# Masks and tables made on the chip, own tokens added by TensorE, and a weight loaded in fifteen pieces

## The chip, the cores and the metric

The kernel runs on the 8 cores of one Trainium2 chip. Each core has five engines with their own instruction streams: TensorE (PE), VectorE (DVE), ScalarE (ACT), GpSimd (POOL) and the sync engine (SP), which here issues all DMA transfers. They meet through semaphores. The metric is the device time in microseconds of the slowest core. Before the change it is 254.49 us, the median of two runs (254.11 and 254.87).

## What is computed

One transformer block on 512 tokens of width 1024, in 32-bit floats. A wide projection `w_in` feeds three branches: a gated linear recurrence, a sparse attention that keeps the 128 best keys of each token, and a cross-attention to 256 memory rows. Their gated sum goes through `w_out`, the tokens are added, and an MLP with squared ReLU follows. Cut to what matters here:

```python
def dsa_mix(...):
    q_idx = rope(jnp.einsum('btc,chd->bthd', c_q, w_qidx), pos)
    causal = key_pos[None, :] <= tpos[:, None]
    score = jnp.where(causal[None], score, -jnp.inf)
    _, idx = lax.top_k(score, topk)
    ...
    return jnp.einsum('bthc,hcv->bthv', o_lat, w_uv).reshape(B, T, DSA_WIDTH)

def reference(...):
        xn = rmsnorm(h, attn_norm_w[l])
        proj = xn @ w_in[l]
        ...
        merged = (gates[:, :, 0] * (o_a @ w_br_hgrn[l])
                  + gates[:, :, 1] * (o_b @ w_br_dsa[l])
                  + gates[:, :, 2] * (o_c @ w_br_mem[l]))
        h = h + merged @ w_out[l]
        m = rmsnorm(h, mlp_norm_w[l])
        h = h + jnp.square(jax.nn.relu(m @ w_mlp_up[l])) @ w_mlp_down[l]
    return rmsnorm(h, final_norm_w)
```

## The kernel before

Each core computes 64 tokens of its own (`Q`), and nothing is exchanged between cores: a core gets all tokens before its own as well, for keys and values. So every core streams the whole set of weights from memory, 79 MB, through a ring of buffers in SBUF.

`PE_ORDER` at the top is the program: a list of steps, in the order in which TensorE takes them. A step has 0 to 4 weight units of 1024 KB (some are smaller). The sync engine issues the transfers in the same order from its loop over `UNITS`; before each it waits until the last user of the slot is through (`used(sp, before[n])`, L510 is the transfer). There are nine ring slots (`SLOTS`), and twelve more places that become free on the way. `slot_of` is worked out when the program is built: each unit gets the place that is free first.

The program has two parts. Up to about 140 us come the steps whose result must be precise: `hf`, `sm`, `hv`, `km`, `vm` multiply split operands, three matmuls for one (L659 to L661). A split weight has a high part `w_hi` made by ScalarE (L1085) and a low part `w_lo` made by POOL (L570). The tokens `x` are split in the same way at the start, by ScalarE (`x_hi`, L1099) and VectorE (`x_lo`, L1318; `w_lo` of the first weight is L1314). Among them lie the plain steps such as `gate` and `hqg`. Then come the attentions, the `br` steps, `out`, and the MLP (`up` L678, `down` L1051, its last group L1043), all of plain 32-bit matmuls on 64 rows of tokens, of which two run side by side on the two halves of the columns.

Besides the stream, SP loads small tensors at fixed places of its loop: `cst` (an identity of 128x128, for transposes), `row`, `rk` (rotary tables of all keys), `rq` (rotary tables of the own tokens), `causal` (a mask of 64x512, which ScalarE copies to the other 64 partitions), `uk` and `uv` (two weights of the sparse attention), `lmask` (masks of the recurrence, 64x448, copied likewise) and `xo` (the own tokens, added to the result of `out` at L1558). `xo`, `xsum` and `causal` share one buffer, so SP waits for `bias_made` before it loads `xo`. `final_row` comes last.

`uv` is read in `sparse_out` (L736), inside the step `("br", 2)`. `out` runs by halves of its columns (`packed_by_halves`, L696): first all four units for the left half, then for the right one. `ahead` and `WITHIN` put small transposes (L708) between its units.

The end of the program: after the last `down` unit VectorE adds (L1574), ScalarE squares, TensorE sums over the columns (L1008), POOL takes the root (L574), both scale, and SP stores (L550).

Of the kernel before, what the change touches and what calls it, by code (L numbers as in the profile page):

```python
# [17 lines left out]
CORES = 8  # L18
# [31 lines left out]
N_COLS = V_HG + H  # L50
# [40 lines left out]
SLOTS = 9  # L91
# [120 lines left out]
def hybrid_block(nc, x, xown, mem, stream, w_uk, wuv, const, rope_k, rope_q, levmask, mask, cols, rows, final_rows, out):  # L212
# [26 lines left out]
    lmask = place("lmask", [P, (NL + 1) * Q], RK_AT)  # L239
# [9 lines left out]
    xq = place("xq", [P, KT, Q])  # L249
    XS_AT = region(16384)  # L250
# [47 lines left out]
    XO_AT = region(N * 4)  # L298
    xo = place("xo", [P, N], XO_AT)
    xsum = place("xsum", [P, T], XO_AT)  # L300
    causal = place("causal", [P, T], XO_AT)
    RELU_AT = region(4096)
    relu = place("relu", [P, 2, T], RELU_AT)
    w_hi += [place("w_hi4", [P, UNIT // 2], RELU_AT, r32)]
# [7 lines left out]
    res = place("res", [P, N], WORK_AT)  # L312
    x_rb = place("x_rb", [P, T], BIAS_AT)
# [98 lines left out]
    with ctx:  # L412
        bank = [ctx.enter_context(nc.psum_tensor(f"bank{n}", [P, N], f32)) for n in range(BANKS)]

        def sem(name):
# [11 lines left out]
        first_half_in, last_half_in, mem_in, ident_in, first_in, rows_in, rq_in, masks_in, uk_in, uv_in, xo_in, final_in = (  # L427
            sem("first_half_in"), sem("last_half_in"), sem("mem_in"), sem("ident_in"), sem("first_in"), sem("rows_in"), sem("rq_in"),
            sem("masks_in"), sem("uk_in"), sem("uv_in"), sem("xo_in"), sem("final_in"))
# [16 lines left out]
        merged_ready, h_squared, fold_made, causal_made, lmask_in, lmask_made, v_odd_made, bias_made = (  # L446
            sem("merged_ready"), sem("h_squared"), sem("fold_made"), sem("causal_made"), sem("lmask_in"), sem("lmask_made"),
            sem("v_odd_made"), sem("bias_made"))
# [39 lines left out]
        def bank_of(key):  # L488
            return bank[TURN[key][0]]
# [8 lines left out]
        def _(sp):  # L498
# [20 lines left out]
            for n in range(1, len(UNITS)):  # L519
# [3 lines left out]
                if step == ("sm", 1, 0):  # L523
                    sp.dma_start(ident, const).then_inc(ident_in, 16)
# [30 lines left out]
        def _(pool):  # L555
# [28 lines left out]

            link(pool.memset(minus_half, -0.5))
# [27 lines left out]
            pool.wait_ge(ident_in, 16)  # L613
# [7 lines left out]
        def _(pe):  # L621
# [60 lines left out]
            def packed_by_halves(step, lhs, ready=(), ahead={}):  # L682

                units, hw = UNITS_OF[step[0]], N // 2
                for right, key in enumerate(step + (side,) for side in SIDES):
                    free(key)
                    for n in range(units):
# [5 lines left out]
                        for kk in range(2):  # L693
                            for side in range(2):
                                ws = (kk * 2 + side) * N + right * hw
                                last = pe.matmul(bank_of(key)[side * Q:(side + 1) * Q, 0:hw], lhs(2 * n + kk), w[:, ws:ws + hw],  # L696
                                                 start=n == 0 and kk == 0, stop=n == units - 1 and kk == 1)
# [31 lines left out]
            def sparse_out():  # L729

                taken(pe, ("pv",))
                pe.wait_ge(uv_in, 16)
# [15 lines left out]
            for step in PE_ORDER:  # L748
# [19 lines left out]
                elif name == "rs":  # L768

                    pe.wait_ge(ident_in, 16)  # L770
# [219 lines left out]
                elif name == "out":  # L990
                    packed_by_halves(step, lambda kk: of_rows(mgT, kk), {0: ("mgT", "left"), 2: ("mgT", "right")},
# [745 lines left out]
```

## Time and profile before

| | |
|---|---|
| median of two runs | 254.49 us |
| the profiled execution | 253.54 us |
| its span, slowest core (5) | 251.7 us |
| spans of the 8 cores | 248.9 to 251.7 us |
| TensorE busy | 232.1 us, 92% |
| VectorE, ScalarE, POOL busy | 117.1, 89.8, 62.5 us |
| DMA queue of SP | 79.43 MB, 93.8% of 16 engines |
| TensorE's granted clock | 0.993 to 0.998 |

The span is the time from the first to the last instruction of a core; the execution's own time has some 1.8 us around it. The profile is of the slowest core. "Busy" for TensorE counts time in which a matmul is in its pipeline. The share of a DMA queue is the time that its packets took, over the span of 16 engines. In a timeline each row is a run of equal instructions of one engine: its start, the time that it covers, the engine, the line, the operation and how many; at the end, in brackets, how long the engine was idle before and what ended that.

### The profile page before, as it was taken

The numbers are of one execution on the slowest core, as the hardware profiler recorded it, in microseconds if no ns is written. First come the engines' busy times: TensorE is split into PE (matmuls) and PEld (weight loads), VectorE is DVE, ScalarE is ACT, GpSimd is POOL, SyncE is SP. The second block draws the span as 40 slices with busy tenths as digits, with TensorE's granted clock in tenths as the row PEclk, the third lists the DMA queues.
The fourth block names the chain that finished last, engine by engine and source line by source line (L and its number), as shares of the span: only waits on it lengthen the run. The fifth ranks groups of instructions, "written<-read, shape, count | busy, mean of one in ns | idle before, by whom it ended". The sixth has DMA issues, their size and how long they took to land.

```text
span 251.7 us, 3621 instructions; the slowest of 8 cores (248.9 to 251.7 us)
## 1 busy us (share of the span) xinstructions
PE 232.1 (92%) x1451; PEld 144.5 (57%) x1451; DVE 117.1 (47%) x215; ACT 89.8 (36%) x169; POOL 62.5 (25%) x50
## 2 busy tenths in 40 slices
PE   0899999999999999999989998999999999997681
PEld 0678596674566564677978554845433335564351
DVE  1689322567999999999942028432200000000012
ACT  4595349338519430577126025611100011000001
POOL 0006389323802930082719500000000000000000
PEclk9999999999999999999999999999999999999998
DMA  5999999999999999999999999999999999999911
GB/s 136 295 344 331 341 317 334 331 333 353 324 332 355 325 329 338 350 332 323 344 320 362 333 310 328 337 350 324 354 338 347 342 341 332 335 358 338 323 74 44
DMA packets 13285, 79.66 MB, mean 316 GB/s; under 512 B 1874, under 2 KB 2194, under 8 KB 4692
## 3 DMA queue, kind: packets, MB, share of 16 engines
q1 hardware_dynamic: 13268, 79.43, 93.8%
q8 instruction: 12, 0.20, 0.3%
q14 instruction: 5, 0.04, 0.1%
HBM read 79.16 MB, written 0.26 MB: 315 GB/s over the span
## 4 chain that ended last, share of the span: by engine, by line
PE 49%; issue 43%; POOL 3%; DMA 2%; ACT 1%; SPq 0%; DVE 0%; POOLq 0%; ACTq 0%
PE bank L678 13%; PE bank L659 10%; PE bank L660 9%; PE bank L661 9%; POOL w_lo L570 3%; PE bank L708 2%; DMA xr<-in_x 2%; PE bank L931 1%; PE bank L830 1%; PE bank L850 1%; PE bank L920 1%; PE bank L745 1%; ACT w_hi L1085 0%; DVE x_lo L1318 0%; ACT x_hi L1099 0%
## 5 line engine op out<-in xcount | busy, mean ns | idle before, releaser
L570 POOL TENSOR_TENSOR w_lo<-slot,w_hi 128x1024 fp32r<-128x1024 f32 (+1 forms) x17 | 42.5, 2516 | 57.3 <-ACT w_hi L1085 57.2
L678 PE MATMUL bank<-slot,xq 128*64 128x512 f32 (+1 forms) x160 | 33.3, 556 | 0.0
L574 POOL TENSOR_TENSOR stat<-stat 128x2 f32<-128x2 f32 (+3 forms) x5 | 4.8, 957 | 107.9 <-DVE stat L1581 106.1
L678 PE MATMUL bank<-slot,hT 128*64 128x512 f32 x128 | 28.5, 595 | 0.0
L1574 DVE SCALAR_TENSOR_TENSOR h<-bank,stat,h 128x256 f32<-128x256 f32 x2 | 1.0, 483 | 57.3 <-PE bank L1043 57.3
L1051 PE MATMUL bank<-slot,uT 128*64 128x256 f32 x192 | 21.6, 381 | 2.1 <-DMA slot<-in_stream 2.1
L1085 ACT ACTIVATE w_hi<-slot 128x1024 fp32r<-128x1024 f32 (+1 forms) x18 | 18.3, 1045 | 13.7 <-DMA slot<-in_stream 9.6
L659 PE MATMUL bank<-w_hi,x_hi 128*128 128x512 f32 (+2 forms) x64 | 23.0, 360 | 0.0
L660 PE MATMUL bank<-w_lo,x_hi 128*128 128x512 f32 (+2 forms) x64 | 22.5, 351 | 0.0
L661 PE MATMUL bank<-w_hi,x_lo 128*128 128x512 f32 (+2 forms) x64 | 22.4, 351 | 0.0
L659 PE MATMUL bank<-x_hi,w_hi 128*128 128x512 f32 x32 | 13.7, 429 | 7.5 <-DVE x_lo L1318 7.5
L678 PEld LDWEIGHTS bank<-slot,xq 128*64 128x64 f32 x160 | 10.5, 136 | 16.1 <-issue 14.6
L1051 PEld LDWEIGHTS bank<-slot,uT 128*64 128x64 f32 x192 | 13.4, 137 | 9.7 <-DMA slot<-in_stream 3.0
L678 PEld LDWEIGHTS bank<-slot,hT 128*64 128x64 f32 x128 | 8.8, 137 | 16.1 <-issue 15.9
L659 PEld LDWEIGHTS bank<-w_hi,x_hi 128*128 128x128 f32 x64 | 12.1, 188 | 4.0 <-issue 2.4
L660 PE MATMUL bank<-x_lo,w_hi 128*128 128x512 f32 x32 | 13.2, 412 | 0.0
L661 PE MATMUL bank<-x_hi,w_lo 128*128 128x512 f32 x32 | 13.1, 410 | 0.0
L661 PEld LDWEIGHTS bank<-w_hi,x_lo 128*128 128x128 f32 x64 | 12.0, 188 | 1.7
L660 PEld LDWEIGHTS bank<-w_lo,x_hi 128*128 128x128 f32 x64 | 12.0, 188 | 1.6
L659 PEld LDWEIGHTS bank<-x_hi,w_hi 128*128 128x128 f32 x32 | 6.4, 200 | 10.2 <-DVE x_lo L1318 7.9
L1262 ACT ACTIVATE u<-bank 128x512 f32<-128x512 f32 x4 | 2.4, 598 | 25.8 <-PE bank L678 25.8
L1443 DVE MAX8 stat<-work 128x8 f32<-128x512 f32 x16 | 11.1, 697 | 0.6
(271 smaller groups left out, 397.3 us busy)
## 6 DMA issues: line engine op xcount, KB each, us to landing
slot<-in_stream SPq DMA_DIRECT2D x66, 1024.0 KB, 18.5
xr<-in_x SPq DMA_DIRECT2D x3, 512.0 KB, 9.3
slot<-in_stream SPq DMA_DIRECT2D x3, 512.0 KB, 28.3
slot<-in_stream SPq DMA_DIRECT2D x2, 640.0 KB, 24.4
memr<-in_mem SPq DMA_DIRECT2D x1, 1024.0 KB, 25.5
slot<-in_stream SPq DMA_DIRECT2D x2, 488.0 KB, 11.4
slot<-in_stream SPq DMA_DIRECT2D x1, 976.0 KB, 18.8
slot<-in_stream SPq DMA_DIRECT2D x2, 256.0 KB, 4.8
```

What stands on the lines that cost most here:

```text
L570: pool.tensor_tensor(lo, whole, hi.bitcast(f32), ALU.subtract).then_inc(split_done, 1)
L574: return pool.tensor_tensor(rs, ms, minus_half[:, 0:rs.shape[-1]], ALU.pow)
L659: pe.matmul(out_ap, l_hi, r_hi, start=first, stop=False)
L660: pe.matmul(out_ap, l_hi, r_lo, start=False, stop=False)
L661: return pe.matmul(out_ap, l_lo, r_hi, start=False, stop=last)
L678: last = pe.matmul(bank_of(key)[side * Q:(side + 1) * Q, at:at + width], lhs(n * ks + kk), w[:, ws:ws + width], start=kx == 0, stop=kx == ...
L708: last = pe.transpose(bank_of(key)[0:width, n * rows_:(n + 1) * rows_], src, ident[0:rows_, 0:rows_])
L745: last = pe.matmul(bank_of(key)[:, t:t + 1], squares[:, t * P:(t + 1) * P], one, start=True, stop=True)
L830: last = pe.matmul(bank_of(key)[side * Q:(side + 1) * Q, 0:width], cqT[:, n, :], w[:, ws:ws + width], start=n == 0, stop=n == 1)
L1051: last = pe.matmul(bank_of(key)[side * Q:(side + 1) * Q, 0:hw], of_rows(uT[:, g, :], 2 * n + kk), w[:, ws:ws + hw], start=g == 0 and n == ...
L1085: act.activation(hi, whole, ACT.Copy).then_inc(hi_made, 1)
L1443: link(dve.max(m8, work[:]))
```

## The change

- The identity, the causal mask and the masks of the recurrence are no longer loaded. POOL writes a row that counts from 0 to 511 (`iota`, into `count_up`), and VectorE compares it with 15 new columns of `col`: six instructions at its start, between the differences of the lower bounds and the first `w_lo`. `cols` grows from 39 to 54 columns for them.
- `rq` is copied by ScalarE out of `rk`, whose first 64 rows hold the same angles.
- `xo` is gone. ScalarE copies the own tokens (`x_own`, still turned, straight from `xr`) after the squares, and TensorE adds them to the bank of `out` by eight matmuls with the identity (`own_tokens`), four at the head of each half. VectorE then only copies the bank to `h1`.
- `uv` is loaded by fifteen transfers of 2, 3, ..., 15 and 9 rows (`UV_ROWS`), 128 rows together.
- The ring has 10 slots in place of 9. SP's waits for `bias_made` and for the bank of `ms` go with the transfers that they guarded.
- `x_own`, `causal` and `lmask` have buffers of their own, and the program is built with `dynamic_dma_scratch_size=1024`.

```diff
-SLOTS = 9
+SLOTS = 10
+UV_ROWS = tuple(range(2, 16)) + (9,)
...
-                if step == ("sm", 1, 0):
-                    sp.dma_start(ident, const).then_inc(ident_in, 16)
...
-                    sp.dma_start(rq[:], rope_q).then_inc(rq_in, 16)
-                if step == ("hv", 0, 0):
-                    full(sp, ("ms",))
-                    sp.dma_start(causal[0:Q, :], mask).then_inc(masks_in, 16)
...
-                    sp.dma_start(uv[:], wuv).then_inc(uv_in, 16)
-                    sp.dma_start(lmask[0:Q, :], levmask).then_inc(lmask_in, 16)
-                if at == 0 and step == ("out",):
-
-                    sp.wait_ge(bias_made, 1)
-                    sp.dma_start(xo[:], xown).then_inc(xo_in, 16)
+                    at_row = 0
+                    for count in UV_ROWS:
+                        rs_ = slice(at_row, at_row + count)
+                        sp.dma_start(uv[rs_, :], wuv[rs_, :]).then_inc(uv_in, 16)
+                        at_row += count
...
+            pool.iota(count_up[:], [[1, T]], base=0, channel_multiplier=0, allow_small_or_imprecise_dtypes=True).then_inc(
+                counted_up, 1)
...
+            def own_tokens(key, right):
+
+                for kk in range(right * HP, KT, 4):
+                    for n in range(HP):
+                        side, c = kk // 4, n * P
+                        pe.matmul(bank_of(key)[side * Q:(side + 1) * Q, c:c + P], x_own[:, kk + n, :], ident, start=n == 0,
+                                  stop=False)
+
...
-                pe.wait_ge(uv_in, 16)
+                pe.wait_ge(uv_in, 16 * len(UV_ROWS))
...
+            act.activation(x_own[:], xr[:, :, 0:Q], ACT.Copy).then_inc(x_own_made, 1)
...
+            act.wait_ge(rows_in, 32)
+            for side in range(2):
+                act.activation(rq[side * Q:(side + 1) * Q, :], rk[0:Q, 0, :], ACT.Copy).then_inc(rq_made, 1)
...
-            act.wait_ge(masks_in, 16)
-            act.activation(causal[Q:P, :], causal[0:Q, :], ACT.Copy).then_inc(causal_made, 1)
...
-            act.wait_ge(lmask_in, 16)
-            act.activation(lmask[Q:P, :], lmask[0:Q, :], ACT.Copy).then_inc(lmask_made, 1)
...
+            dve.wait_ge(counted_up, 1)
+            column = lambda at: col[:, at:at + 1]
+            own_count = count_up[:, 0:Q]
+            dve.tensor_scalar(ident, count_up[:, 0:P], column(V_ROW), None, ALU.is_equal).then_inc(ident_made, 1)
+            dve.tensor_tensor(steps[:], own_count.unsqueeze(1).to_broadcast([P, 2 * NL, Q]),
+                              col[:, V_LEVELS:V_LEVELS + 2 * NL].unsqueeze(2).to_broadcast([P, 2 * NL, Q]),
+                              ALU.is_ge).then_inc(steps_made, 1)
...
-                dve.wait_ge(xo_in, 16)
-                take(dve.tensor_tensor(h1[:, cs], xo[:, cs], bank_of(key)[:, 0:N // 2], ALU.add), key)
+                take(dve.tensor_copy(h1[:, cs], bank_of(key)[:, 0:N // 2]), key)
```

VectorE's first rows, of the program before (`stat` holds small statistics, `col` the columns, `cst` the identity and its fold):

```order
L1298 TENSOR_TENSOR stat<-col,stat 128x4
L1314 TENSOR_TENSOR w_lo_187<-slot_165,w_hi_51 128x512
L1318 SCALAR_TENSOR_TENSOR x_lo<-xr,col,x_hi 128x512 x2
L1314 TENSOR_TENSOR w_lo_187<-slot_165,w_hi_51 128x512
L1318 SCALAR_TENSOR_TENSOR x_lo<-xr,col,x_hi 128x512 x2
```

The same place now:

```order
L1309 TENSOR_TENSOR stat<-col,stat 128x4
L1314 TENSOR_SCALAR cst<-count_up,col 128x128
L1315 TENSOR_TENSOR steps<-count_up,col 128x768
L1318 TENSOR_SCALAR lmask<-count_up,col 128x64
L1319 TENSOR_SCALAR causal<-count_up,col 128x64
L1320 TENSOR_SCALAR causal<-count_up,col 128x448
L1322 TENSOR_TENSOR lmask<-steps 128x384
L1339 TENSOR_TENSOR w_lo_191<-slot_168,w_hi_51 128x512
L1343 SCALAR_TENSOR_TENSOR x_lo<-xr,col,x_hi 128x512 x2
```

Six instructions now stand ahead of the first `w_lo`.

SP's rows at the head of the step `("km", 0, 0)`, before:

```order
L510 DMA slot_146<-in_stream 128x2048
L537 DMA uk<-in_uk 128x512
L538 DMA uv<-in_wuv 128x512
L539 DMA lmask<-in_levmask 64x448
L510 DMA slot_150<-in_stream 128x2048
```

The same place now:

```order
L515 DMA slot_147<-in_stream 128x2048
L536 DMA uk<-in_uk 128x512
L540 DMA uv<-in_wuv 2x512
L540 DMA uv<-in_wuv 3x512
L540 DMA uv<-in_wuv 4x512
...
L540 DMA uv<-in_wuv 14x512
L540 DMA uv<-in_wuv 15x512
L540 DMA uv<-in_wuv 9x512
L515 DMA slot_150<-in_stream 128x2048
```

Between `uk` and the next weight stand fifteen issues in place of two.

TensorE's rows at the step `out` (L696 of before is L706 now, the transposes L708 are L718), before:

```order
L708 MATMUL bank<-cst,merged 128x128 x2
L696 MATMUL bank<-slot_148,obT 64x256 x4
L696 MATMUL bank<-slot_146,mgT 64x256 x4
L708 MATMUL bank<-cst,merged 128x128 x2
L696 MATMUL bank<-slot_150,mgT 64x256 x4
L696 MATMUL bank<-slot_158,mgT 64x256 x4
L696 MATMUL bank<-slot_159,mgT 64x256 x4
L696 MATMUL bank<-slot_146,mgT 64x256 x4
```

The same place now:

```order
L718 MATMUL bank<-cst,merged 128x128 x2
L706 MATMUL bank<-slot_157,obT 64x256 x4
L687 MATMUL bank<-cst,x_own 64x128 x4
L706 MATMUL bank<-slot_149,mgT 64x256 x4
L718 MATMUL bank<-cst,merged 128x128 x2
L706 MATMUL bank<-slot_147,mgT 64x256 x4
L706 MATMUL bank<-slot_150,mgT 64x256 x4
L706 MATMUL bank<-slot_161,mgT 64x256 x4
L687 MATMUL bank<-cst,x_own 64x128 x4
L706 MATMUL bank<-slot_149,mgT 64x256 x4
```

The four matmuls with `x_own` stand at the head of each half.

## Rows read from the trace of the kernel before

**Rows 1.** The page's slices: PE, DMA share, GB/s, in 40 equal slices of the span.

```profile
PE   0899999999999999999989998999999999997681
...
DMA  5999999999999999999999999999999999999911
GB/s 136 295 344 331 341 317 334 331 333 353 324 332 355 325 329 338 350 332 323 344 320 362 333 310 328 337 350 324 354 338 347 342 341 332 335 358 338 323 74 44
```

**Rows 2.** Timeline of core 5: start us, us, engine line operation, [idle before <-releaser].

```profile
230.41 1.95 PE L1051 MATMUL bank<-slot,uT 128*64 128x256 f32 x16 [0.96 <-DMA slot<-in_stream]
...
242.28 3.67 PE L1043 MATMUL bank<-slot,uT 128*64 128x256 f32 x32 [0.55 <-DMA slot<-in_stream]
...
248.94 0.35 SPq L550 DMA_DIRECT2D out<-res  x1
```

**Rows 3.** Timeline of core 2, TensorE.

```profile
235.00 1.95 PE L1043 MATMUL bank<-slot,uT 128*64 128x256 f32 x16
...
241.87 3.67 PE L1043 MATMUL bank<-slot,uT 128*64 128x256 f32 x32 [1.52 <-DMA slot<-in_stream]
```

**Rows 4.** The cores: span and mean granted clock.

```profile
core 2: 251.3 us, clock 0.997
...
core 5: 251.7 us, clock 0.996
```

**Rows 5.** One line's instructions, L510 (the weight transfers): issue to landing.

```profile
DMA to landing us min/median/max: 9.7/18.8/35.5
```

**Rows 6.** Windows of core 5; the last two columns are DMA share and GB/s.

```profile
240.00:242.00 2.00, 1.73 (x16) 0.86 (x12) 0.11 (x1) 0.00 (x0) 0.00 (x0) 1.00 0.22 90
242.00:244.00 2.00, 1.72 (x16) 1.20 (x18) 0.79 (x2) 0.51 (x2) 0.00 (x0) 1.00 0.12 47
244.00:246.00 2.00, 2.00 (x21) 1.12 (x16) 0.00 (x0) 0.00 (x0) 0.00 (x0) 1.00 0.04 12
```

**Rows 7.** The DMA view: tensor, issuing queue, KB each, us to landing.

```profile
uk<-in_uk SPq DMA_DIRECT2D x1, 256.0 KB, 15.6
uv<-in_wuv SPq DMA_DIRECT2D x1, 256.0 KB, 15.5
xo<-in_xown SPq DMA_DIRECT2D x1, 256.0 KB, 14.8
...
causal<-in_mask SPq DMA_DIRECT2D x1, 128.0 KB, 23.0
lmask<-in_levmask SPq DMA_DIRECT2D x1, 112.0 KB, 15.6
cst<-in_const SPq DMA_DIRECT2D x1, 64.0 KB, 16.3
rq<-in_rope_q SPq DMA_DIRECT2D x1, 48.0 KB, 25.2
```

**Rows 8.** Timeline of core 5, the sync engine's issues.

```profile
83.24 0.64 SPq L537 DMA_DIRECT2D uk<-in_uk  x1
83.92 0.52 SPq L538 DMA_DIRECT2D uv<-in_wuv  x1
84.48 0.68 SPq L539 DMA_DIRECT2D lmask<-in_levmask  x1
```

**Rows 9.** Timeline of core 5, TensorE ahead of the out step.

```profile
170.20 0.44 PE L708 MATMUL bank<-cst,merged 128*128 128x128 f32 x2 [0.22 <-DVE merged L1552]
170.56 1.08 PE L696 MATMUL bank<-slot,obT 128*64 128x256 f32 x8
```

**Rows 10.** Timeline of core 5, VectorE at the start.

```profile
5.80 0.69 DVE L1314 TENSOR_TENSOR w_lo<-slot,w_hi 128x512 fp32r<-128x512 f32 x1 [2.67 <-ACT w_hi L1096]
...
12.96 1.23 DVE L1314 TENSOR_TENSOR w_lo<-slot,w_hi 128x1024 fp32r<-128x1024 f32 x1 [0.87 <-ACT w_hi L1096]
```

**Rows 11.** Timeline of core 5, POOL.

```profile
22.76 1.74 POOL L588 TENSOR_TENSOR xq<-x_hi,x_lo 128x512 f32<-128x512 f32 x1
```

**Rows 12.** Timeline of core 5, ScalarE after the squares.

```profile
27.62 1.93 ACT L1085 ACTIVATE w_hi<-slot 128x976 fp32r<-128x976 f32 x2 [5.33 <-DMA slot<-in_stream]
```

More of the change, by code:

```diff
@@ L209, in split_table, with hybrid_block @@
     return halves
-def hybrid_block(nc, x, xown, mem, stream, w_uk, wuv, const, rope_k, rope_q, levmask, mask, cols, rows, final_rows, out):
+def hybrid_block(nc, x, mem, stream, w_uk, wuv, rope_k, cols, rows, final_rows, out):
     f32, r32 = mybir.dt.float32, mybir.dt.float32r
@@ L249, in hybrid_block @@
     xq = place("xq", [P, KT, Q])
+    x_own = place("x_own", [P, KT, Q])
+    causal = place("causal", [P, T])
+    lmask = place("lmask", [P, (NL + 1) * Q])
     XS_AT = region(16384)
@@ L297, in hybrid_block @@
     uv = place("uv", [P, DH * VD], QX_AT + 4096)
[L298 to L301, printed above, removed]
+    xsum = place("xsum", [P, T])
     RELU_AT = region(4096)
     relu = place("relu", [P, 2, T], RELU_AT)
+    steps = place("steps", [P, 2 * NL, Q], RELU_AT)
     w_hi += [place("w_hi4", [P, UNIT // 2], RELU_AT, r32)]
@@ L312, in hybrid_block @@
     res = place("res", [P, N], WORK_AT)
+    count_up = place("count_up", [P, T], WORK_AT)
     x_rb = place("x_rb", [P, T], BIAS_AT)
@@ L680, in packed, with packed_by_halves @@
                     done_with(last, step, n)
-            def packed_by_halves(step, lhs, ready=(), ahead={}):
+            def own_tokens(key, right):
[4 more added lines that the diff above has]
+                                  stop=False)
+            def packed_by_halves(step, lhs, ready=(), ahead={}, first=None):
                 units, hw = UNITS_OF[step[0]], N // 2
@@ L686, in packed_by_halves @@
                     free(key)
+                    if first:
+                        first(key, right)
                     for n in range(units):
@@ L696, in packed_by_halves @@
                                 last = pe.matmul(bank_of(key)[side * Q:(side + 1) * Q, 0:hw], lhs(2 * n + kk), w[:, ws:ws + hw],
-                                                 start=n == 0 and kk == 0, stop=n == units - 1 and kk == 1)
+                                                 start=not first and n == 0 and kk == 0, stop=n == units - 1 and kk == 1)
                         if right:
@@ L1451, in _ @@
             link(dve.tensor_scalar(bias[:], work[:], TAKEN, NEG, ALU.not_equal, ALU.mult))
-            dve.wait_ge(causal_made, 1)
-            dve.tensor_tensor(bias[:], bias[:], causal[:], ALU.min).then_inc(bias_made, 1)
+            dve.tensor_tensor(bias[:], bias[:], causal[:], ALU.min)
             for kk in range(KT):
@@ L1586, in shape_constants @@
 def shape_constants(core):
-    s, t = np.arange(P)[:, None], np.arange(P)[None, :]
-    const = (s == t).astype(np.float32)
-    s, t = s[:Q], t[:, :Q]
-    levmask = np.concatenate([(s // (2 * m) == t // (2 * m)) & (s % (2 * m) < m) & (t % (2 * m) >= m) for m in LEVELS]
-                             + [s == t], axis=1).astype(np.float32)
+    s = np.arange(P) % Q
+    starts = [np.where(s % (2 * m) < m, s // (2 * m) * (2 * m) + m, 2 * Q) for m in LEVELS]
+    columns = [np.arange(P), s, np.full(P, T - core * Q)] + starts + [at + m for at, m in zip(starts, LEVELS)]
+    columns = np.stack(columns, axis=1).astype(np.float32)
     own = core * Q + np.arange(Q)
     place = np.concatenate([own, own[0] - (T - Q) + np.arange(T - Q)])
-    seen = (place[None, :] >= 0) & (place[None, :] <= own[:, None])
-    mask = np.where(seen, 0.0, NEG).astype(np.float32)
     def table(pos):
@@ L1607, in shape_constants @@
     rope_k = table(np.maximum(place, 0)).reshape(TT, P, QK).transpose(1, 0, 2).reshape(P, TT * QK)
-    return const, levmask, mask, rope_k, table(np.concatenate([own, own]))
+    return columns, rope_k
 def weight_units(a):
@@ L1706, in lay_out @@
     for core in range(CORES):
-        const, levmask, mask, rope_k, rope_q = shape_constants(core)
+        columns, rope_k = shape_constants(core)
         own = tokens[core * Q:(core + 1) * Q]
```

47 lines of the change are left out of this document (26 added, 21 removed).

## The prediction

> **What bounds the kernel now.** I read the slices of the page first. TensorE is busy in nearly every slice from the third to the 36th [rows 1], which looks like a kernel bound by TensorE. The DMA row under it is just as full: 9 in 37 of the 40 slices, at a flat 310 to 360 GB/s [rows 1]. Two resources are full at once, so the question is which of them the end hangs on.
>
> The end answers it. In the matmuls of the last ten microseconds of the stream TensorE waits for the next weights: on core 5, which sets the time, the unit at 230.41 starts on a DMA landing and so does the one at 242.28 [rows 2]. A 1024 KB unit costs TensorE 1.83 us (32 records in 3.67 us). Between the two rows lie four units, 7.3 us of work in 11.87 us. So TensorE lost 4.5 us there and 0.96 us before the first: about 5.5 us of slack on core 5. Core 2, nearly as slow, has less: 241.87 less 235.00 is 6.87 us for two units worth 3.66, so 3.2 us of slack [rows 3, 4]. From the last start to the output's issue the chain is fixed: 248.94 less 242.28 is 6.66 us [rows 2].
>
> So the end is the landing of the last weights plus a fixed tail, and weights land as fast as the queue drains. The queue never runs dry: a weight transfer lands a median of 18.8 us after its issue, since some six others stand ahead of it [rows 5]. A byte that need not be moved brings every later landing forward, until TensorE's slack is used up.
>
> One more thing is in the last windows of core 5. Its DMA share is 0.22, 0.12 and 0.04 in the three windows from 240 us [rows 6], and 0.12 of 16 engines is two. Fourteen engines were done by about 242 us, and two laggards carried the last unit. On this core the time is that of the slowest DMA engines, not of the mean.
>
> **The change, part by part.** *Bytes.* Removed are xo 256 KB, causal 128, lmask 112, cst 64 and rq 48: 608 KB [rows 7]. The columns tensor grows from 39 to 54 floats a partition, 7.5 KB. Net 600.5 KB, or 0.615 MB. At the middle of the GB/s row, 336, that is 1.83 us. Small transfers may cost more than their bytes: lmask was issued at 84.48 and landed 15.6 us later (100.08), uv at 83.92 and 15.5 us later (99.42), so 112 KB took 0.66 us where the rate gives 0.34 [rows 7, 8]. If causal, of the same half-tile shape, cost 0.3 us too much as well, the gain is 2.5 us. I take 1.9, ends 1.8 and 2.5.
>
> *The value-up weight.* The same 256 KB now come in fifteen transfers of 2 to 15 rows of 2 KB. uk and uv, 256 KB each, landed at 98.84 and 99.42: 0.58 us for 128 rows on 16 engines, 0.07 us a row [rows 7, 8]. A transfer of r rows has work for r engines at most. The trace doesn't show which engines it picks, so there are two bounds. Spread evenly, each engine has its 8 rows as before: 0. If every transfer starts on the same engine, that engine has 15 rows in place of 8 (plus 0.5 us) and the sixteenth none (minus 0.6 us). What this does to the end depends on where the two laggards of core 5 are, which no row tells. I take 0, ends -0.6 and +0.5.
>
> The Trainium skill, "DMA: Bandwidth & Descriptors", section "Why a DMA increments its semaphore by 16 and not by 1", says that such a transfer runs on the lowest-numbered engines, as many as it has rows here; by it the uneven bound holds. The Trainium skill, same page, section "Latency and other measured facts", says that engines 7 and 15 are usually slower than the rest; two laggards agree with that, and by it one would be spared its 8 rows and the other would get one more, so that the end would stay within 0.1 us of the 0 that I take if both are equally late.
>
> *SP's issues.* Fifteen issues at 0.52 us (uv's) are 7.8 us, where before uv and lmask took 1.2 [rows 8]. Weight transfers stand behind them, so up to 6.6 us of new delay meets a backlog of 15.5 us: hidden, and it would show if the backlog fell below 7 us. The tenth ring slot lengthens the backlog by one transfer. SP also no longer waits for bias_made ahead of xo. All at 0.
>
> *TensorE.* Own tokens cost eight matmuls of 64x128, in two groups of four. Four matmuls of 64x256 take 1.08 us (8 records), so four of half the width some 0.5; two transposes of 128x128 take 0.44, so four at most 0.9 [rows 9]. Two groups: 1.0 us, at most 1.8. This lies on TensorE's chain, but it comes out of the slack of 3.2 us (core 2) and 5.5 us (core 5).
>
> *VectorE at the start.* Six new instructions come after the lower-bound differences and before the first w_lo. Prices: 128x512 takes 0.69 us and 128x1024 1.23, so 128x768 some 0.96, 128x448 0.61, 128x384 0.54, and the three narrow ones, under a third of the 128x512, some 0.2 each: 2.7 us [rows 10]. The hole before w_lo is 2.67 us (up to 5.80) [rows 10]. They also wait for the iota on POOL; the nearest row is 1.74 us for a 128x512 operation [rows 11], and as the first work of POOL after a few memsets it would be done by some 2.7. First matmul 0.0 to 0.3 us later; if the iota took 4 us, some 2 us later at first, less once the x pieces that land later set the pace. Again TensorE's slack pays.
>
> *ScalarE.* The copy x_own (0.7 us, as a 128x512) falls in front of a wait of 5.33 us for a DMA [rows 12]: 0. Two small copies make rq, and two copies (causal, lmask) go: 0. h1 is a copy in place of an add of equal size: 0.
>
> The sum: -1.9 us, against core 5's span of 251.7. The floor that TensorE sets: core 2, 251.3 - 3.2 + 1.0 + 0.2 = 249.3; so at most -2.4 us of the 251.7. The forecast of 249.8 stands just above it. The profiled execution took 253.54 us, 1.8 more than its span, and lies 0.95 below the median of 254.49. Off the median: 252.6.
>
> **The rivals.** (1) *Balance.* The uneven bound holds and the laggards lose rows: -1.9 - 0.6 = -2.5, stopped by TensorE's floor at -2.4: 252.1. For: two engines end alone [rows 6]. Against: core 2 spreads otherwise, and has the floor. (2) *TensorE becomes the bound.* Own tokens cost 1.8 us and the masks delay its start by 0.6: on core 2 251.3 - 3.2 + 2.4 = 250.5, which is 1.2 under the span of now: 253.3. An engine with 15 rows that is already late would come to about the same (-1.9 + 0.5). For: core 2 has only 3.2 us. Against: both prices are at their upper ends. (3) *Slower.* Each small transfer holds its engines for more than its row. From lmask: 0.66 us less four rows at 0.07 is 0.38 a transfer. Fifteen would cost the first engine 15 x 0.45 = 6.8 us in place of 0.6: +6.2. With -1.9 and up to 3 us by which an ordinary engine of core 5 ends before the laggards, +1.3 to +4.3: 256 to 259, say 257. It decides against the change from a fixed cost of about 0.13 us a transfer (15 x 0.13 = 1.9) on. Against: uv took 0.58 us behind uk, no more than its bytes at 336 GB/s (0.78), so a transfer's fixed cost is hard to see there.
>
> The Trainium skill speaks for the third rival ("DMA: Bandwidth & Descriptors", section "Rules for kernel authors"): below 64 KB a transfer is mostly overhead, and small ones are to be joined. All fifteen are below that (4 to 30 KB). The row of lmask agrees a little, that of uv doesn't.
>
> **How the numbers follow.** Forecast 0.60, balance 0.15, TensorE as the bound 0.15, slower 0.10. A measurement of this kernel can tell about 2% (5.1 us) from no change. Faster by that much would need more than TensorE's floor allows on core 2; 0.03 for a floor misread. Slower by that much is the upper half of the third rival: 0.05. Within 2%: 0.92. The range holds the first three cases with the noise of the median: 251.1 to 254.4 us.
>
> **What would show it.** Right: the DMA share stays near 1 to about 240 us; the last unit starts some 2 us earlier than 242.28 on core 5, with waits for DMA still before it; core 2's waits shrink below 1.5 us. TensorE has no wait on uv in the br step. Wrong: TensorE waiting in the middle of the run (SP's issues or a slow iota), no wait for DMA in the last units (TensorE is the bound), or a share near 0.1 for longer at the end (the short transfers burden the late engines).

## The result and the profile after

| | before | after |
|---|---|---|
| median of all executions | 254.97 us | 250.58 us |
| ratio of the runs side by side | | 0.9834, 95% interval 0.981 to 0.9859 |
| the profiled execution | 253.54 us | 249.55 us |
| its span, slowest core | 251.7 us (core 5) | 247.7 us (core 7) |
| spans of the 8 cores | 248.9 to 251.7 us | 246.4 to 247.7 us |

I forecast 252.6 us with a range down to 251.1, a gain of 1.9 us. The ratio means 4.2 us of the 254.5. That is outside the range, though within 2%.

In many executions of every kernel a die (cores 0 to 3 or 4 to 7) ran at a granted clock near 0.93, so where I compare kernels below I use the spans of the cores on dies whose four cores were all above 0.99, called full clock below, and each kernel against the kernel before on the same chip.

The page after, core 7 (compare [rows 1]):

```profile
span 247.7 us, 3667 instructions; the slowest of 8 cores (246.4 to 247.7 us)
...
PE 232.9 (94%) x1467; PEld 147.0 (59%) x1467; DVE 120.7 (49%) x221; ACT 89.3 (36%) x170; POOL 63.3 (26%) x51
...
PE   0699999999999999999999999899999999999992
...
DMA  5999999999999999999999999999999999999941
...
q1 hardware_dynamic: 12788, 78.81, 94.4%
```

TensorE now has a 9 in the 37th to 39th slice, where it had a 7, a 6 and an 8 before [rows 1]. The timeline of core 7's TensorE after (start us, us, what, count, then in brackets the wait ahead), which answers to [rows 2, 3]:

```profile
221.23 14.03 PE L1062 MATMUL bank<-slot,uT 128*64 128x256 f32 x128
235.09 7.08 PE L1054 MATMUL bank<-slot,uT 128*64 128x256 f32 x64
242.10 0.38 PE L1019 MATMUL bank<-stat,cst 128*128 128x1 f32 x2
243.38 0.38 PE L1019 MATMUL bank<-stat,cst 128*128 128x1 f32 x2 [0.90 <-ACT gated L1287]
```

The last twelve units run in 20.87 us (242.10 less 221.23) without one wait for weights. That is 1.74 us a unit, and it is the same on six of the eight cores of this execution to a hundredth; the other two lose 0.22 and 0.01 us. Before, core 2 took 24.66 us for the same twelve (245.48 less 220.82, rows shown below) and core 5 27.01. So the changed kernel's end is set by TensorE, and its cores lie close together. No wait for weights in the last units is one of the signs that the prediction named for being wrong. The last weights landed at 243.2 us on the average core of the profile before and at 239.5 after, 3.7 us earlier, and TensorE could use only a part of that. At full clock a core of the changed kernel took 247.5 us on average with a standard deviation of 0.52 us (84 spans); on one chip where both ran (a1 below) it was 247.5 with 0.63, against 250.2 with 1.09 before.

The start, VectorE and then POOL of core 7 after, beside [rows 10, 11]:

```profile
3.03 0.16 DVE L1309 TENSOR_TENSOR stat<-col,stat 128x4 f32<-128x4 f32 x1
3.11 0.28 DVE L1314 TENSOR_SCALAR cst<-count_up,col 128x128 f32<-128x128 f32 x1
3.30 0.95 DVE L1315 TENSOR_TENSOR steps<-count_up,col 128x768 f32<-128x768 f32 x1
...
4.86 0.55 DVE L1322 TENSOR_TENSOR lmask<-steps 128x384 f32<-128x384 f32 x1
5.33 0.68 DVE L1339 TENSOR_TENSOR w_lo<-slot,w_hi 128x512 fp32r<-128x512 f32 x1
```

```profile
0.84 0.56 POOL L583 IOTA count_up<- 128x512 f32 x1 [0.39 <-POOLq L1744]
```

The six masks take 2.2 us (3.11 to 5.33) where I had 2.7, the iota 0.56 us, and `w_lo` starts no later than the 5.80 of [rows 10]. The first matmul starts at 7.86 us on the mean of the cores, 7.89 before. The own tokens, TensorE of core 7 (beside [rows 9]):

```profile
172.14 1.08 PE L706 MATMUL bank<-slot,obT 128*64 128x256 f32 x8
173.05 0.66 PE L687 MATMUL bank<-cst,x_own 128*64 128x128 f32 x8
173.49 1.08 PE L706 MATMUL bank<-slot,mgT 128*64 128x256 f32 x8
...
177.51 0.66 PE L687 MATMUL bank<-cst,x_own 128*64 128x128 f32 x8
177.95 1.95 PE L706 MATMUL bank<-slot,mgT 128*64 128x256 f32 x16
```

From start to start a group takes 0.44 us (173.05 to 173.49), the two 0.88 us. The fifteen issues of SP (beside [rows 8]) and ScalarE's copy (beside [rows 12]):

```profile
85.69 7.15 SPq L540 DMA_DIRECT2D uv<-in_wuv  x15
92.89 16.89 SPq L515 DMA_DIRECT2D slot<-in_stream  x8
```

```profile
22.67 0.62 ACT L1118 ACTIVATE x_own<-xr 128x512 f32<-128x512 f32 x1
26.88 1.93 ACT L1096 ACTIVATE w_hi<-slot 128x976 fp32r<-128x976 f32 x2 [3.59 <-DMA slot<-in_stream]
```

None of these steps costs more than its forecast, and the largest saving against it is 1.2 us in the iota, which is hidden, so the missing 2 us are elsewhere. What I had not looked at is one stretch in the middle, and on other cores than core 5. The windows of the kernel before, core 7 (the last two columns are the DMA share and GB/s, 100 to 140 us in one row):

```profile
106.00:110.00 4.00, 4.00 (x19) 1.74 (x19) 3.86 (x6) 3.96 (x7) 0.81 (x1) 1.00 0.57 201
100.00:140.00 40.00, 39.06 (x319) 30.50 (x316) 31.84 (x44) 19.67 (x33) 18.66 (x8) 1.00 0.95 315
```

and of the changed kernel, core 7:

```profile
106.00:110.00 4.00, 4.00 (x19) 1.84 (x19) 3.86 (x6) 3.96 (x6) 0.70 (x1) 1.00 1.04 354
100.00:140.00 40.00, 39.66 (x322) 30.95 (x317) 31.42 (x43) 19.07 (x32) 18.45 (x8) 1.00 1.00 340
```

The queue did run dry before: 5% of 40 us is 2 us on core 7. I call this the idle time of the queue: 40 us times the share by which the mean of the 16 engines falls short of busy. From the packets' own times it was 0.0 to 1.9 us on the eight cores, 0.5 on average, most on cores 7 and 2 (1.9 and 1.1). Core 5, the slowest of this execution, had none. TensorE is busy without a pause then, and SP, with all nine slots full, waits for it to free one. These are SP's waits on core 7 before, from 95 to 112 us (what it waited for, us in total, times, longest us):

```profile
SPq L510 <- PE bank L678: 11.6, 3, 9.2
SPq L510 <- PE bank L661: 5.4, 1, 5.4
```

The longest waits are 9.2 and 5.4 us, while a weight takes some 3 us of the queue (1024 KB at 336 GB/s). With ten slots SP's longest wait in this stretch is 5.7 us, and the changed kernel idles 0.1 us on average.

### The profile page after: what moved, and what is told of

Same layout as the page of the kernel before. It is cut to its first block, busy times and chain, and to the rows that moved or that the text cites. A ratio compares the mean times of both kernels' runs of the same rounds, so it can differ in the third digit from the quotient of the medians.

```text
span 247.7 us, 3667 instructions; the slowest of 8 cores (246.4 to 247.7 us)
## 1 busy us (share of the span) xinstructions
PE 232.9 (94%) x1467; PEld 147.0 (59%) x1467; DVE 120.7 (49%) x221; ACT 89.3 (36%) x170; POOL 63.3 (26%) x51
## 4 chain that ended last, share of the span: by engine, by line
PE 46%; issue 41%; POOL 5%; ACT 4%; DMA 2%; DVE 1%; SPq 0%; POOLq 0%; ACTq 0%
PE bank L678 11%; PE bank L659 11%; PE bank L661 10%; PE bank L660 10%; POOL w_lo L568 4%; DMA xr<-in_x 2%; PE bank L718 2%; PE bank L941 2%; ACT w_hi L1096 1%; ACT b L1183 1%; PE bank L930 1%; POOL stat L572 1%; ACT L1183 1%; PE bank L755 0%; DVE work L1418 0%
## 5 line engine op out<-in xcount | busy, mean ns | idle before, releaser
L661 PE MATMUL bank<-x_hi,w_lo 128*128 128x512 f32 x32 | 13.6, 425 | 0.0
```

The source lines that it names most:

```text
L661: return pe.matmul(out_ap, l_lo, r_hi, start=False, stop=last)
```

## Experiments

Three theories. **B**: the saved bytes make all of the gain, the slot and uv are worth nothing (my forecast). **C**: the tenth slot, by keeping the queue full. **D**: the uneven rows of uv relieve the DMA engine that lags (the expectations of e1 to e4 call it A, and use D for small transfers as such). Beside them, whether TensorE is the changed kernel's floor.

The table compares each run with the kernel before on the same chip. Runs whose names share a letter (a, b, c) were on one chip; so were e1 to e4, and e5, e6, e7 and e10. *avg. core* is the difference of the mean spans with 1.96 standard errors, which take the spans as independent and so are somewhat too small. *idle* is the queue's idle time from 100 to 140 us and *lost* the time beyond 20.87 us that the last twelve units took, both as means over the full-clock cores of the profiled execution.

```
run                        slots uv      saved bytes   avg. core us    idle  lost   ratio (interval)
the kernel before            9   one     -                   0         0.5   3.7
the changed kernel          10   uneven  all                           0.1   0.0    0.983 (0.981-0.986)
a1_changed_again            10   uneven  all           -2.75 +- 0.31   0.0   0.2    0.985 (0.979-0.991)
e3_slots9                    9   uneven  all           -1.11 +- 0.57   1.1   1.9
e5_before_slots10           10   one     none          -0.51 +- 0.30   0.0   4.2    0.997 (0.994-1.001)
e7_bytes_only                9   one     all           -0.85 +- 0.34   1.6   3.2    0.997 (0.995-0.999)
c2_early_bytes_again         9   one     all but xo    -0.16 +- 0.52   2.4   3.4
e10_xo_loaded               10   one     all but xo    -2.33 +- 0.47   0.0   2.5
c1_xo_loaded_split_again    10   uneven  all but xo    -2.63 +- 0.46   0.0   1.1
e1_uv_one                   10   one     all           -2.08 +- 0.69   0.1   0.0
a2_uv_one_again             10   one     all           -2.52 +- 0.35   0.2   0.6
e2_split_before              9   uneven  none          -0.69 +- 0.54   0.3   3.7
a3_slots10_split_before     10   uneven  none          -0.90 +- 0.33   0.0   3.3    0.996 (0.992-1.000)
e4_eight_even               10   8 x 16  all           -2.16 +- 0.41   0.0   1.3
a4_uv_low_half              10   16 x 8  all           -2.64 +- 0.29   0.0   0.4    0.986 (0.983-0.988)
e6_no_own                   10   uneven  all           -3.41 +- 0.34   0.1   1.7    0.986 (0.983-0.989)
```

### The tenth slot

The changed kernel with nine slots, and the kernel before with ten (built with the smaller scratch size, as the changed kernel is):

```diff
-SLOTS = 10
+SLOTS = 9
```

> The changed kernel with 9 ring slots in place of 10. Theories A and B: no difference from the changed kernel (ratio to before 0.983), since the queue has a backlog of 14 us. Theory C (the tenth slot lets the queue run ahead): about 1 us is lost, ratio 0.987.

```diff
-SLOTS = 9
+SLOTS = 10
...
-    nc = bacc.Bacc("TRN2", target_bir_lowering=False, num_devices=CORES)
+    nc = bacc.Bacc("TRN2", target_bir_lowering=False, num_devices=CORES, dynamic_dma_scratch_size=1024)
```

> The kernel before with ten ring slots instead of nine, and nothing else of the change. Theory C (the queue ran dry because SP waited for a slot): the stretch from 108 to 112 us, where core 7 of the kernel before has a DMA share of 0.24 and 74 GB/s, fills to 0.9 or more on all cores, and the time falls by 1.2 to 2.0 us, a ratio of 0.992 to 0.995. Theory B (only the bytes counted, the slot is worth 0, as I forecast): no difference, ratio 0.999 to 1.001.

Without the tenth slot the change is worth 1.1 us (e3) in place of 2.75 (a1, on another chip). But the slot alone is worth 0.5 us (e5), less than the 1.2 to 2.0 that I expected. It does what it should to the queue; core 7 of e5:

```profile
106.00:110.00 4.00, 4.00 (x19) 1.19 (x18) 3.93 (x4) 3.99 (x7) 1.89 (x1) 1.00 1.01 328
100.00:140.00 40.00, 39.17 (x321) 31.16 (x318) 30.74 (x43) 19.68 (x33) 19.68 (x9) 1.00 1.00 336
```

The 0.5 us agree with the 0.5 us of idle queue that it fills, though the error is 0.3. Pure C falls as well as pure B: 0.5 and 0.85 (below) make 1.35, half of the change.

### The bytes

The changed kernel with nine slots and uv in one transfer; then the same with the own tokens loaded and added by VectorE again, so that only masks and tables (344 KB of the 600) are saved:

```diff
-SLOTS = 10
-UV_ROWS = tuple(range(2, 16)) + (9,)
+SLOTS = 9
+UV_ROWS = (P,)
```

> The change with nine slots and uv in one transfer: what is left is the bytes saved, the masks made on the chip and the own tokens on TensorE. Theory B: all of the gain, 4 us, is here, and cores of 247.5 us. Theory C: only the 1.9 us of my forecast less what TensorE gives back, so cores near 249, a ratio of 0.990 to 0.995 to the kernel before, and the dry stretch at 108 to 112 us is still there on some cores.

```diff
+                if at == 0 and step == ("out",):
+                    sp.dma_start(xo[:], xown).then_inc(xo_in, 16)
...
-                    pe.wait_ge(x_own_made, 1)
...
-                take(dve.tensor_copy(h1[:, cs], bank_of(key)[:, 0:N // 2]), key)
+                dve.wait_ge(xo_in, 16)
+                take(dve.tensor_tensor(h1[:, cs], xo[:, cs], bank_of(key)[:, 0:N // 2], ALU.add), key)
```

> Nine slots, uv in one transfer, own tokens loaded as before; only the 344 KB of masks and tables are saved. If nine slots waste them: average core 0.0 to 0.4 us below the kernel before, and 1 us more of idle queue between 100 and 140 us than the 0.5 of the kernel before. If the bytes count wherever they are saved: 1.0 us below, idle time as before.

e7 gains 0.85 us, less than either theory gave it. The 344 KB alone (c2) are worth 0.16 +- 0.52 us, not 1.0, and the idle time rises from 0.5 to 2.4 us. Core 5 of c2:

```profile
106.00:110.00 4.00, 4.00 (x20) 1.89 (x20) 3.86 (x6) 3.97 (x6) 0.62 (x1) 1.00 0.33 123
100.00:140.00 40.00, 39.66 (x322) 30.95 (x319) 31.54 (x43) 19.09 (x32) 18.39 (x8) 1.00 0.92 299
```

This is why the two parts need each other. What is saved ahead of 106 us only fills the nine slots earlier; SP then waits for TensorE to free one, and the saved time is idled away. All three kernels with these savings and nine slots idle more than the kernel before: 1.1 us (e3), 1.6 (e7) and 2.4 (c2). SP issued the 256 KB of `xo` only at 117 us, behind that stretch. With them the bytes come to 0.85 us (e7), close to what those 256 KB take at 336 GB/s (0.78 us).

With ten slots the early bytes count: from e5 to e10, both on one chip, 1.8 us for the 344 KB (2.33 less 0.51), and from a3 to c1, on two chips, 1.7. So slot and bytes are not a sum: alone 0.5 and 0.16, together 2.33. The 1.8 is above the 1.05 us of 344 KB. What the other 0.7 is stays open (the small tensors may cost the queue more than their bytes, or it is the error of 0.5).

The same kernel as c2 also ran beside the b runs of a later section. On that chip no core had the full clock: nearly all lay between 0.93 and 0.98.

> Nine slots, uv in one transfer, own tokens loaded and added by VectorE as in the kernel before: what is left of the change is the masks and tables made on the chip, so 344 KB less, all of it before 110 us (1.0 us of the queue). If nine slots waste them (the queue waits for a slot at 108 to 112 us anyway): the queue's idle time by 140 us grows by 0.7 us or more over the kernel before (3.7 us), and the average core gains 0.0 to 0.3 us, ratio 0.998 to 1.001. If the bytes count wherever they are saved, as my forecast has it: 1.0 us faster, ratio 0.995 to 0.997.

There its cores 4 and 5 (mean clock 0.976) averaged 250.5 us over the executions, the kernel before 250.9, and the eight cores of the profiled execution idled 1.1 to 3.6 us between 100 and 140 us. That agrees, but weakly, as TensorE decided there.

### uv in fifteen transfers

> The changed kernel with uv loaded by one transfer of 128 rows again; all else as changed. Theory A (the short transfers take rows from the late DMA engines): only the bytes are left of the gain, some 2.2 us of the 4.4, ratio to the kernel before near 0.991, TensorE waits for weights again in its last units, and the DMA share shows laggards at the end on some cores. Theory B (the bytes removed did it all): ratio 0.983 as with the full change, and no wait in the last units. Theory C (the tenth slot): also 0.983.

> The kernel before with only this edit: uv in fifteen transfers of 2 to 15 and 9 rows. Theory A: 1.5 to 2 us faster (ratio 0.993), and the two engines that work alone at the end of core 5 are gone or shorter. Theory B: no difference (0.998 to 1.002). The third rival of the prediction: 1 us or more slower.

> The changed kernel with uv in eight transfers of 16 rows each: many small transfers, but one row for each of 16 engines in every one. Theory A (it is the uneven spread that helps): like uv in one transfer, ratio near 0.991. Rival D (small transfers as such help, or the delay of SP's issues does): like the full change, 0.983.

e1 sets `UV_ROWS = (P,)`, e2 is the kernel before with the fifteen transfers, e4 sets `(16,) * 8`. These alone do not tell whether anything hangs on it. So the question was put again on one chip: the changed kernel itself (a1), with uv in one transfer (a2), the kernel before with ten slots and the fifteen transfers (a3), and the changed kernel with transfers of 8 rows (a4):

```diff
-UV_ROWS = tuple(range(2, 16)) + (9,)
+UV_ROWS = (8,) * 16
```

> The changed kernel once more, as the measure for the three kernels beside it on the same chip. Its core spans were 247.5 us on average and spread by only 0.5 us (the standard deviation over 84 undisturbed cores), against 1.0 to 1.3 us for every kernel with uv in one transfer. If that is the change's and not the chip's: again 247.3 to 247.8 us, spread 0.5, ratio 0.981 to 0.985.

> The changed kernel with uv in one transfer. Theory D (the uneven rows load the 16 DMA engines unevenly and so relieve the one that lags behind, which is last in every transfer once the queue no longer runs dry): the last of the sixteen landings of a weight comes 3 us or more behind the middle one in the last 30 us, where the changed kernel has 1.7; cores near 248.5 with a spread of 1.0, the slowest of the eight 1.2 to 1.8 us later than in the changed kernel, ratio 0.986 to 0.990. My forecast (uv is worth 0): no difference from the changed kernel, 0.981 to 0.985.

> The kernel before with ten slots and uv in fifteen transfers; none of the bytes are saved and the own tokens are loaded. The slot alone took the 0.9 us of dry queue away, but the lag of the last landing grew from 2.1 to 3.7 us and the time stayed (0.9974). Theory D with C: the two together keep what each alone loses, lag near 2.5 us, ratio 0.988 to 0.993. If uv is worth 0: as the slot alone, 0.996 to 0.999.

> The changed kernel with uv in sixteen transfers of 8 rows. If a transfer of fewer than 16 rows goes to the first engines only, eight engines carry 16 rows and eight none, and the engine that lags, if it is always one of the latter, is relieved as in the changed kernel: lag 1.5 to 2.2 us, cores near 247.5, ratio 0.981 to 0.985. If it is one of the former, the lag rises by 0.7 us to 3.5 or more, cores 249 or more. If rows are dealt to all engines in turn, nothing is relieved: lag near 3, as with sixteen rows (3.4) and with one transfer, cores 248.4, ratio 0.986 to 0.990.

On the average core, one transfer in place of fifteen costs 0.23 +- 0.32 us (a2 against a1, one chip). Five pairs differ by it alone: a1/a2, e2/before, a3/e5, e3/e7, c1/e10. In all five the uneven form is ahead, by 0.23, 0.69, 0.39, 0.26 and 0.30 us. Only the second is beyond its error, and it falls to 0.41 +- 0.62 when one more die of e2 is counted, on which a core had exactly 0.99. So on the average core the split is worth some 0.3 us. Slot and split without the bytes (a3) gain 0.90 us, a ratio of 0.996, where D together with C expected 0.988 to 0.993. Sixteen transfers of 8 rows (a4) do as well as the fifteen, with an average core of 247.6 us as theory D had it, though not with its lag (below).

For the slowest core it may be worth more, which the average hides. Take the executions in which all eight cores had a clock above 0.98. The changed kernel and a4, whose transfers have 2 to 15 rows, took 249.55 to 250.83 us in sixteen of them. With transfers of 16 or 128 rows there are only three: 251.78 (e1), 251.30 (a2) and 251.54 (e4), each above all sixteen, and 1.4 us above their mean. But they are three, and e1 and e4 ran on another chip than a1 and a4. The slowest of the four cores of a full-clock die, on one chip, differs less: 248.5 +- 0.5 us in a2 against 248.1 +- 0.2 in a1. So theory D is neither shown nor excluded: its 1.2 to 1.8 us on the slowest core fit these three executions, and the worth of the split for the metric lies open between some 0.3 and 1.4 us.

Which DMA engines carried the short transfers no trace tells, and the lag does not settle it. From the landing records, the last of the sixteen landings came behind the middle one at 230 us by 1.7 and 2.6 us in the changed kernel's two profiles, 2.1 and 3.2 with one transfer, 2.7 in a4 (1.5 to 2.2 expected), 3.6 in e4. The lag also differs from run to run of one kernel.

The same records show what the dry stretch does besides: in e5, whose queue never pauses, the lag grows from 1.4 us at 30 us to 3.9 at 230; in c2 it is 2.0 us ahead of the pause and 0.8 after it. In a pause the late engines catch up. So part of what it costs the others comes back, which may be why the slot alone gives little; no run tests that.

The Trainium skill, "DMA: Bandwidth & Descriptors", section "Rules for kernel authors", has transfers below 64 KB as mostly overhead that should be joined. Here the measurement decides against it: fifteen of 4 to 30 KB on a full queue were no slower than one of 256 KB (a1 against a2), and SP's 7.15 us of issues were covered.

### Is TensorE the floor

The eight matmuls of the own tokens taken out, so that this kernel leaves that addition out of its result (e6), or replaced by the load and VectorE's addition again (e10, c1). The edit of e6:

```diff
-                        pe.matmul(bank_of(key)[side * Q:(side + 1) * Q, c:c + P], x_own[:, kk + n, :], ident, start=n == 0,
-                                  stop=False)
+                        pass
...
-                                                 start=not first and n == 0 and kk == 0, stop=n == units - 1 and kk == 1)
+                                                 start=n == 0 and kk == 0, stop=n == units - 1 and kk == 1)
```

> The changed kernel without the eight matmuls that add the own tokens to the result of w_out; that addition is left out of the computation. All loads are as in the changed kernel. If TensorE bounds it: 0.8 to 1.2 us faster than the changed kernel (cores near 246.5). If the weights bound it: no difference (cores near 247.4).

> The changed kernel with uv in one transfer and the own tokens loaded again (256 KB, a buffer of its own) and added by VectorE, so TensorE has eight matmuls fewer. Theory that TensorE bounds the changed kernel (its last units wait for nothing): 0.6 to 1.0 us faster than the changed kernel, cores near 246.6, ratio to the kernel before 0.977 to 0.981. If the weights still bound it: 256 KB more at 336 GB/s make it 0.8 us slower, cores near 248.3, ratio 0.985 to 0.988.

> As the changed kernel, but with the own tokens loaded (256 KB more) and added by VectorE. On a chip of clock 0.99, against the kernel before: if TensorE is the floor of the changed kernel, the average core falls by 3.4 us or more (the changed kernel: 2.75); if weights and TensorE are level there, the weights take over and it falls by 1.9 to 2.6 us, with a spread of 0.9 us or more.

Neither tail is free of waits any more. Core 2 of e6:

```profile
219.63 14.03 PE L1061 MATMUL bank<-slot,uT 128*64 128x256 f32 x128
233.49 1.90 PE L1053 MATMUL bank<-slot,uT 128*64 128x256 f32 x16
237.07 1.95 PE L1053 MATMUL bank<-slot,uT 128*64 128x256 f32 x16 [1.69 <-DMA slot<-in_stream]
239.51 3.67 PE L1053 MATMUL bank<-slot,uT 128*64 128x256 f32 x32 [0.48 <-DMA slot<-in_stream]
243.11 0.38 PE L1018 MATMUL bank<-stat,cst 128*128 128x1 f32 x2
```

and core 5 of c1:

```profile
236.67 1.95 PE L1047 MATMUL bank<-slot,uT 128*64 128x256 f32 x16 [0.46 <-DMA slot<-in_stream]
239.76 3.67 PE L1047 MATMUL bank<-slot,uT 128*64 128x256 f32 x32 [1.14 <-DMA slot<-in_stream]
```

TensorE starts its twelve units 0.9 us earlier in e6 (219.8 on average against 220.7) and loses 1.7 us in them: the weights are last again. e6 gains 3.41 us on its chip against 2.75 for the changed kernel on another. c1 gains 2.63, where 3.4 or more was expected if TensorE alone were the floor. e10 was expected to gain 0.6 to 1.0 us over the changed kernel or to lose 0.8; against a2, with uv in one transfer as well but on another chip, it lost 0.2 with an error of 0.6. So in the changed kernel the two resources are nearly level: when TensorE has less to do, the last weights set the end. Three more runs and b4 put them on one chip, but that chip granted less clock:

> The changed kernel as the measure for the three beside it, on the same chip: average core 2.6 to 2.9 us below that of the kernel before, spread 0.5 to 0.65 us, ratio 0.981 to 0.986.

> The changed kernel without the addition of the own tokens (left out of the computation). If TensorE is the floor of the changed kernel's cores: the average core 0.6 to 0.9 us faster than in the changed kernel beside it, with a wider spread, since the weights' last landing then decides on some cores. If the weights bound the changed kernel: within 0.2 us of it.

> The changed kernel with the own tokens loaded again into a buffer of their own (256 KB, 0.8 us of the queue) and added by VectorE; uv stays in fifteen transfers. If TensorE alone is the floor: 0.5 us or more faster than the changed kernel. If the two are balanced in the changed kernel, as its tail looks (last landing 7.9 us before the end, TensorE without a wait): the weights take over, average core 0.3 to 0.9 us slower, spread near 1, slowest core 1.0 to 1.5 us slower.

On its cores 4 and 5 (mean clock 0.977 to 0.980) the changed kernel averaged 250.7 us, without own tokens 249.9, with them loaded 249.7, and the kernel before 250.9. With a slower TensorE the eight matmuls are paid nearly in full, 0.9 to 1.1 us with errors of some 0.4, and the change brings nearly nothing on these cores. So the floor is TensorE's. At full clock no kernel that computes the whole block beats the changed one.

## Why the prediction was wrong

**"The queue never runs dry" failed.** I took it from the median of 18.8 us from issue to landing [rows 5] and from core 5's slices [rows 1]. The same row has a minimum of 9.7 us; on core 7 the minimum was 7.2, and there the queue was at 201 GB/s between 106 and 110 us. From this step came "The tenth ring slot lengthens the backlog by one transfer. [...] All at 0". In truth my bytes term needed that slot: with nine the 344 KB gave 0.16 us (c2) and all 600 KB 0.85 (e7), and the slot alone gave 0.5 (e5).

The runs add up to the change on the average core in this way, each against the kernel before on its chip: ten slots 0.5 (e5), then the early bytes 1.8 more (e10), then the own tokens by TensorE in place of 256 KB only 0.2 more (a2), then the split of uv 0.2 (a1), together 2.75, each step with an error of 0.3 to 0.6. My 1.9 for all bytes stands close to the 2.0 of the two byte steps by luck: it had the 344 KB at 1.05 us and the 256 KB at 0.78, and no need of the slot for either.

**The floor of TensorE was set too high.** This is what put the lower end of my range too high. I had 249.3 us from core 2, and the changed kernel's cores average 247.5. Core 2's slack was 3.8 and not 3.2 us: 0.2 of that is the unit price, since 1.83 us holds the pipeline's end once too often (1.74 in a row without waits), and 0.4 are short delays ahead of 235.00 and of 245.48 that the rows show without a bracket. And core 2 had started late. Its first matmul before, and after:

```profile
8.54 0.80 PE L659 MATMUL bank<-x_hi,w_hi 128*128 128x512 f32 x1 [8.54 <-DVE x_lo L1318]
```

```profile
7.95 0.79 PE L659 MATMUL bank<-x_hi,w_hi 128*128 128x512 f32 x1 [7.95 <-DVE x_lo L1343]
```

That delay was of this core in this execution: core 5 started at 7.48 in the same one, and the mean was 7.89. So core 2's floor comes to 251.3 - 3.8 + 0.9 - 0.65 = 247.75. Its tail before, with the waits that the slack is made of, is this:

```profile
220.82 14.03 PE L1051 MATMUL bank<-slot,uT 128*64 128x256 f32 x128
...
238.40 1.95 PE L1043 MATMUL bank<-slot,uT 128*64 128x256 f32 x16 [1.45 <-DMA slot<-in_stream]
...
245.48 0.38 PE L1008 MATMUL bank<-stat,cst 128*128 128x1 f32 x2
```

Over the eight cores the slack was 2.2 to 6.1 us, 3.7 on average. Less 0.9 for the own tokens, 2.8 us could be gained on the average core; 2.75 were.

**A term was missing: the slowest of eight.** The metric takes the slowest core. It lay 1.5 us above the mean of the eight before (13 executions on two chips) and 0.9 after (9 executions; 0.8 in 3 more). I took my gain off one core's span and carried it to the median unchanged. So the maximum gained 0.6 to 0.7 us more than the mean. That the end moved from the landings, which scatter, to TensorE, which does so less, fits this; a part may be the split of uv, since the three executions above without it lay 1.6 to 2.0 us above their mean. A smaller term lies outside the spans. The executions' time less their slowest span was 2.1 us on average before (the same 13) and 1.85 after (the same 12), though I had it at 1.8 for both; why is open. 2.75, 0.65 and 0.25 make 3.65 of the 4.2 us, and the interval of the ratio is 3.6 to 4.8 us.

The other steps, by their own numbers. The bytes' size, 1.9 us, could stand only with ten slots. The packets of SP's queue took 2.7 us less of the 16 engines (236.5 us on the average core before, 233.8 after), but two profiles of the changed kernel differ in this by 0.6 us, so that the size is not settled. uv at 0 with ends of -0.6 and +0.5 held on the average core (some 0.3 us faster); for the slowest core it is open. The row on engines 7 and 15 that the prediction takes from the Trainium skill ("DMA: Bandwidth & Descriptors", section "Latency and other measured facts") is marked there as specific to transfers whose descriptors are written by software, and all weights here go over the hardware queue (`q1 hardware_dynamic`). So it does not carry over, and the landings do not name their engine. That core 5 had two laggards holds: fourteen of the sixteen landings of its last unit were in by 241.8 us, the other two at 244.1 and 244.7. SP's issues, 7.15 us for 7.8, were covered: the DMA share from 106 to 110 us is 1.04. Own tokens: 0.88 for 1.0. VectorE's masks: 2.2 for 2.7, and no delay of the start. ScalarE: 0.62 us ahead of a wait of 3.59. The 1.8 us between span and time held in the profiled execution (249.55 less 247.7). Of the rivals, the third, slower by small transfers, did not show in any run. The first had the sign of its uv term, at half its size on the average core. The second came true in its mechanism, with none of its time: TensorE did become the bound, at 247.5 and not at 250.5.

## What to carry to other kernels

A ring that looks full by its median backlog can still run dry where the consumer frees slots slowly, and on some cores only: read the DMA share in windows of 2 to 4 us, on every core, and the minimum backlog, not the median. Bytes saved ahead of such a place can be idled away unless the ring gets deeper, and a deeper ring alone may have little to do; ask of each saved byte on which side of the next dry place it lies. Read a floor over all cores, since one core's late start is no property of the kernel. Where the metric is the slowest core, look at the scatter of the cores as well as at their average.

## What I had not expected of the hardware

The landings of one transfer drifted apart on a queue that did not pause: from 30 to 230 us the lag of the last behind the middle one grew by 2.5 us in e5, and by 0.5 to 2.3 in the other full-queue profiles with all bytes saved. Around a pause of 2.4 us on average (c2) it fell from 2.0 to 0.8. Two chips differ by 1.0 us in the average core of the same kernel (250.2 and 251.2 us, 76 and 116 spans) at a granted clock above 0.99, and a third granted most cores 0.93 to 0.98.
